# Inverse turned by VectorE, stick-breaking sums as two rounded products, and a new order of steps in two transformer blocks

### What does this kernel compute?

```python
# second block, gated delta rule, chunks of C = 128
lower = jnp.where(strict, jnp.einsum('bhncd,bhnsd->bhncs', k_beta, k) * decay, 0.0)
rhs = jnp.concatenate([v * beta[..., None], k_beta * jnp.exp(g)[..., None]], axis=-1)
sol = lax.linalg.triangular_solve(lower, rhs, left_side=True, lower=True, unit_diagonal=True)

# second block, stick-breaking attention
z = jnp.einsum('bqhd,bkhd->bhqk', qb, k).astype(jnp.float32) * scale
log_1m = jnp.where(strict, jax.nn.log_sigmoid(-z), 0.0)
log_stick = lax.cumsum(log_1m, axis=3, reverse=True) - log_1m
a = jnp.where(strict, jnp.exp(jax.nn.log_sigmoid(z) + log_stick), 0.0)

# first block, attention with a window of one block back, and sinks
s = jnp.where(mask[None, :, None, None], s, -1e30)
m = jnp.maximum(jnp.max(s, axis=-1, keepdims=True), sink)
e = jnp.exp(s - m)
probs = (e / (jnp.sum(e, axis=-1, keepdims=True) + jnp.exp(sink - m))).astype(v.dtype)
```

### Which lines change?

Block 2, inverse: the turned copy `tri` was made by TensorE transposes into PSUM and ScalarE copies. Now VectorE's transpose, which turns each 32x32 block, makes it after levels 0 to 4, when the matrix holds nothing outside diagonal blocks of up to 32. TensorE and ScalarE still turn it after level 5. The filling work between the lower and the upper product is in another order.

Block 2, stick-breaking sums: one fp32 product became two fp32r products, of the softplus values rounded by ScalarE (`sp_hi`) and of VectorE's remainder (`sp_lo`), with the constants -1 and 0 rounded once in layer 0 (`neg_r`). The split of the first embedding unit moves ahead, into slots 12 and 13.

Block 1: scores run two steps ahead instead of one, with a third buffer `sm`; convolution taps are spread as 3, 4 and then 5 per step, and some stand before the last rotation; the first three output blocks are normalized before the convolution's own normalization.

```diff
@@ -791,7 +792,6 @@
                                     last.then_inc(s["v_mm"], 1)
                                 if n >= 11:
                                     rotate(n - 10)
-                            rotate(4)
...
                             pe.wait_ge(s["conv_in"], CT)
+                            for j in range(3):
+                                tap(j)
+                            rotate(4)
+                            for j in range(3, 7):
+                                tap(j)
                             pe.wait_ge(s["v_tok"], 1)
                             scores(0)
+                            scores(1)
                             for m in range(PAIRS):
-                                if m + 1 < PAIRS:
-                                    scores(m + 1)
-                                for j in range(6 * m, min(6 * m + 6, TAPS)):
+                                for j in range(7 + 5 * m, min(12 + 5 * m, TAPS)):
                                     tap(j)
+                                if m + 2 < PAIRS:
+                                    scores(m + 2)
                                 turn(m)
                                 if m:
                                     values(m - 1)
...
                                 w = P if m < 4 else 2 * P
                                 dve.wait_ge(s["s_mm"], m + 1)
-                                if due(m - 1):
-                                    dve.wait_ge(s["prob"], 2 * m - 2)
+                                if due(m - 2):
+                                    dve.wait_ge(s["prob"], 2 * m - 4)
                                 for e in range(2):
                                     hd = m % 4 * 2 + e
-                                    v.tensor_tensor_reduce(sm[:, m % 2, e, 0:w], BK[m % 2][:, e * 256:e * 256 + w],
+                                    v.tensor_tensor_reduce(sm[:, m % 3, e, 0:w], BK[m % 2][:, e * 256:e * 256 + w],
                                                            c("band")[:, 2 * P - w:2 * P], -HD ** -0.5,
                                                            negsink[:, hd:hd + 1], ALU.add, ALU.min,
                                                            negm[:, 2 * m + e:2 * m + e + 1])\
...
                             scale(0)
+                            scale(1)
                             for m in range(PAIRS):
-                                if m + 1 < PAIRS:
-                                    scale(m + 1)
+                                if m + 2 < PAIRS:
+                                    scale(m + 2)
...
                                             .then_inc(s["ln_ready"], 1)
+                            dve.wait_ge(s["o_root"], 1)
+                            v.reciprocal(ss[:, 1, 0:3], ss[:, 1, 0:3]).then_inc(s["dve_step"], 1)
+                            dve.wait_ge(s["dve_step"], st.up("dve_step"))
+                            for b in range(NB - 1):
+                                norm_o(b)
...
-                            dve.wait_ge(s["o_root"], 1)
-                            v.reciprocal(ss[:, 1, 0:3], ss[:, 1, 0:3]).then_inc(s["dve_step"], 1)
-                            dve.wait_ge(s["dve_step"], st.up("dve_step"))
-                            norm_o(0)
-                            norm_o(1)
-                            norm_o(2)
...
+                PIECES, READS = 10, 9
+                BLOCKS32 = 4
...
+                    return "eg_ready", t + 1
+
+                def tri_count(t, lv, hd):
+                    if lv > BLOCKS32:
+                        return "tri_turned", 2 * t + hd + 1
+                    return "tri_ready", 2 * ((BLOCKS32 + 1) * t + lv) + hd + 1
...
+                def dve_turn(dve, s, t, lv, hd):
+                    if lv:
+                        dve.wait_ge(s["inv_ready"], turn(t, lv, hd) + 1)
+                    else:
+                        dve.wait_ge(s["tri0"], 2 * t + hd + 1)
+                        if t:
+                            dve.wait_ge(s["u_mm"], turn(t - 1, LEVELS, hd) + 1)
+                    nc.vector.transpose(tri[hd][:, :, :].rearrange("p b f -> p (b f)"),
+                                        tri_t[t % 2][hd][:, :, :].rearrange("p b f -> p (b f)"))\
+                        .then_inc(s["tri_ready"], 1)
...
                         nc.vector.tensor_tensor(x[:, :, :], x[:, :, :], view(DB[hd]), ALU.subtract)\
                             .then_inc(s["inv_ready"], 1)
+                        if lv <= BLOCKS32:
+                            dve_turn(dve, s, t, lv, hd)
...
-                        ins = nc.tensor.matmul(bank[:, at_ + (jb - kb) * P:at_ + T - kb * P],
-                                               c("neg_tri" if jb == kb else "neg_one"), sp_b[:, OFF[jb]:OFF[jb + 1]],
-                                               start=False, stop=(jb == NB - 1), skip_group_check=True)
+                        for sp in (sp_hi, sp_lo):
+                            ins = nc.tensor.matmul(bank[:, at_ + (jb - kb) * P:at_ + T - kb * P],
+                                                   neg_r[:, int(jb > kb), :], sp[:, OFF[jb]:OFF[jb + 1]], start=False,
+                                                   stop=(jb == NB - 1 and sp is sp_lo), skip_group_check=True)
...
                         pe_sb_logits(pe, s, hd)
                     if k == 2:
-                        pe.wait_ge(s["z_sp"], 3 * hd + 3)
+                        pe.wait_ge(s["sp_low"], hd + 1)
...
+                    if k == 1:
+                        act.wait_ge(s["z_sp"], 3 * hd + 3)
+                        nc.scalar.activation(sp_hi[:, :], sp_b[:, :], ACT.Copy).then_inc(s["sp_high"], 1)
...
+                def dve_sb_low(dve, s, phase):
+                    hd, k = divmod(phase, 4)
+                    if k == 2:
+                        dve.wait_ge(s["sp_high"], hd + 1)
+                        nc.vector.tensor_tensor(sp_lo[:, :], sp_b[:, :], sp_hi[:, :].bitcast(F32), ALU.subtract)\
+                            .then_inc(s["sp_low"], 1)
...
                         pe_pre(pe, s, 0, i)
                     pe_sb(pe, s, 0)
                     for i in range(3, PIECES):
-                        if i == 10:
-                            pe_idle(DB[0], 0, 14)
                         pe_pre(pe, s, 0, i)
+                    pe_idle(DB[0], 0, 14)
                     pe_sb(pe, s, 1)
                     for t in range(GT):
                         for lv in range(1, LEVELS + 1):
                             slot = t * LEVELS + lv - 1
                             more = t + 1 < GT
                             pe_lower(pe, s, t, lv)
-                            if slot < 15:
-                                pe_sb(pe, s, slot + 2)
-                            if lv == 6 and more:
-                                pe_pre(pe, s, t + 1, 10)
-                            pe_upper(pe, s, t, lv)
                             if t and lv == 1:
                                 pe_out(pe, s, t - 1, 0)
                             if t and 2 <= lv <= 4:
                                 pe_new(pe, s, t - 1, lv - 1)
                             if more and lv <= 5:
                                 pe_pre(pe, s, t + 1, 2 * lv - 2)
-                            if lv < LEVELS:
-                                pe_turned(pe, s, t, lv)
+                            if slot < 15:
+                                pe_sb(pe, s, slot + 2)
+                            pe_upper(pe, s, t, lv)
                             if t and 2 <= lv <= 4:
                                 pe_out(pe, s, t - 1, lv - 1)
+                            if more and lv <= 5:
+                                pe_pre(pe, s, t + 1, 2 * lv - 1)
+                            if BLOCKS32 < lv < LEVELS:
+                                pe_turned(pe, s, t, lv)
                             if more and lv == LEVELS:
                                 if t:
                                     pe.wait_ge(s["s_state"], 6 * t)
                                 else:
                                     pe.wait_ge(s["eg_ready"], 1)
                                 pe_idle(BK[2], 0, 8)
-                            if more:
-                                pe_pre(pe, s, t + 1, 2 * lv - 1)
                         if not more:
                             pe_idle(BK[0], 0, 4)
                         pe_uw(pe, s, t)
...
                     act_sb(act, s, st, 0)
                     act_eg(act, s, st, 0)
                     act_sb_late(act, s, st, 0)
-                    act_tri0(act, s, st, 0)
                     act_sb(act, s, st, 1)
+                    act_sb_late(act, s, st, 1)
                     for t in range(GT):
                         for lv in range(1, LEVELS + 1):
                             slot = t * LEVELS + lv - 1
...
                                 act_sb(act, s, st, slot + 2)
                             if lv == 2 and more:
                                 act_dec(act, s, st, t + 1, 0)
-                            if lv < LEVELS:
```

(70 more changed lines are left out.)

### What does the profiler show before the change?

One profiled execution on the slowest core, in us unless ns is written; L12 is line 12 of the kernel. 1 busy time (PEld: TensorE's weight loads), 2 busy tenths in 40 slices (PEclk: granted clock), 3 DMA queues, 4 the chain that ended last, 5 costly groups with the idle time before them and its releaser, 6 DMA issues. The chain is left out here.

```text
span 4011.0 us, 47153 instructions
## 1 busy us (share of the span) xinstructions
PE 3862.0 (96%) x18062; PEld 3085.2 (77%) x18062; DVE 2293.3 (57%) x3153; ACT 1544.4 (39%) x2245; POOL 507.6 (13%) x366
## 2 busy tenths in 40 slices
PE   8999989999999998999989999999999999999997
PEld 6888658888788875888877678788877767878886
DVE  5455756445544475644567653675576664375656
ACT  3224643223322365322343544343343454443333
POOL 1001721000100064100020012200010002220002
PEclk9999989999999998999999999999999999999999
DMA  4333203333233320233332100122233110022232
GB/s 149 97 97 110 63 16 97 98 96 111 86 98 97 105 84 11 92 95 97 103 102 79 43 17 1 48 95 96 99 102 105 58 37 1 6 79 95 95 100 79
DMA packets 87021, 315.03 MB, mean 79 GB/s; under 512 B 10016, under 2 KB 10400, under 8 KB 86176
## 3 DMA queue, kind: packets, MB, share of 16 engines
q1 hardware_dynamic: 83664, 302.43, 23.4%
q10 hardware_dynamic: 3152, 9.74, 0.8%
HBM read 307.94 MB, written 2.10 MB: 77 GB/s over the span
## 5 line engine op out<-in xcount | busy, mean ns | idle before, releaser
L383 ACT ACTIVATE wh<-raw 128x1024 fp32r<-128x1024 f32 x564 | 597.5, 1059 | 1629.7 <-PE ps L403 1317.4
L401 PE MATMUL ps<-xh,wh 128*128 128x512 f32 x2336 | 917.8, 393 | 16.9 <-DVE xl L466 10.3
L402 PE MATMUL ps<-xl,wh 128*128 128x512 f32 x2336 | 910.6, 390 | 0.0
L403 PE MATMUL ps<-xh,wl 128*128 128x512 f32 x2336 | 910.4, 390 | 0.0
L387 DVE TENSOR_TENSOR wl<-raw,wh 128x1024 fp32r<-128x1024 f32 x564 | 695.1, 1232 | 191.0 <-ACT wh L383 190.2
L401 PEld LDWEIGHTS ps<-xh,wh 128*128 128x128 f32 x2336 | 439.8, 188 | 113.3 <-issue 19.8
L402 PEld LDWEIGHTS ps<-xl,wh 128*128 128x128 f32 x2336 | 439.8, 188 | 93.8 <-issue 3.6
L403 PEld LDWEIGHTS ps<-xh,wl 128*128 128x128 f32 x2336 | 439.5, 188 | 91.9
L401 PE MATMUL ps<-fh,wh 128*128 128x512 f32 x1016 | 397.1, 391 | 4.0 <-DVE wl L387 4.0
L402 PE MATMUL ps<-fl,wh 128*128 128x512 f32 x1016 | 395.4, 389 | 0.0
L403 PE MATMUL ps<-fh,wl 128*128 128x512 f32 x1016 | 395.3, 389 | 0.0
(11 more groups left out here) (468 smaller groups left out, 5617.2 us busy)
## 6 DMA issues: line engine op xcount, KB each, us to landing
raw<-in_w SPq DMA_DIRECT2D x564, 512.0 KB, 3.5
con<-in_consts SPq DMA_DIRECT2D x1, 2053.5 KB, 14.2
h<-in_x SPq DMA_DIRECT2D x4, 512.0 KB, 7.1
p_t<-in_p ACTq DMA_DIRECT2D x4, 512.0 KB, 4.2
w1k<-in_w1c ACTq DMA_DIRECT2D x2, 1024.0 KB, 4.8
w1v<-in_w1c ACTq DMA_DIRECT2D x2, 1024.0 KB, 7.2
out<-h SPq DMA_DIRECT2D x8, 256.0 KB, 2.1
dup_k<-roped ACTq DMA_DIRECT2D x8, 128.0 KB, 3.5
```

Source lines behind the costliest of these rows:

```text
L383: nc.scalar.activation(wh[k % 2][:, :], raw[k % 4][:, :], ACT.Copy).then_inc(s["w_hi"], 1)
L401: nc.tensor.matmul(DB[k % 2][:, :], a, hi(q), start=(q == order[0]), stop=False)
L402: nc.tensor.matmul(DB[k % 2][:, :], a, lo(q), start=False, stop=False)
L403: last = nc.tensor.matmul(DB[k % 2][:, :], b, hi(q), start=False, stop=(q == order[-1]))
```

### How fast was the old version?

| | before |
|---|---|
| time, median of 3 runs | 4013.84 us (4010.78 to 4013.84) |
| the profiled execution | 4012.73 us, span 4011.0 us |
| TensorE (PE) busy | 3862.0 us, 96% |
| VectorE (DVE) busy | 2293.3 us, 57% |
| ScalarE (ACT) busy | 1544.4 us, 39% |
| GpSimd (POOL) busy | 507.6 us, 13% |
| mean granted TensorE clock | 0.983 |

### Did it help?

The edit hardly moved the run time (-0.33%).

The changed kernel takes 4000.96 us (median of 7 runs, 3992.25 to 4005.42) against 4013.07 us (4010.64 to 4013.84): ratio 0.9967, 95% interval [0.9956, 0.9979]. It is 12 us faster where 42 were forecast, and outside the stated range.

A forecast was written before the change was run, and what follows sets the result against it. The prediction took TensorE to bound the kernel in block 2's mixing stage. Its terms, 28 - 7 + 14 - 5 + 12 = 42 us, gave likeliest 3972 us, range 3948 to 3996; faster by over 0.2% had chance 0.93.

The forecast's parts named there:

- thirty sets of TensorE transposes: Block 2's inverse: turns after levels 1 to 4 and the first turn leave TensorE, about 0.93 us each, 28 us saved.
- 7 of new waits: Block 2's inverse: VectorE's turns make the second head's lower product wait, above all in the third group; 7 us given back.
- 14 from the sums: Block 2's stick-breaking sums: two fp32r products instead of one fp32 save 1.8 us per head, times 8 heads, 14 us.
- 10 from block 1: Block 1: convolution taps and earlier normalization fill two TensorE waits of 12.2 and 10.4 us; 10 us gained.
- 2 from an earlier weight split: The weight split made earlier was taken to gain 2 us, counted together with block 1's 10 as 12.
- the new order hides most, and I give back 5 us: Block 2's sums: a ScalarE copy and VectorE subtraction lengthen their path some 2.7 us, mostly hidden; 5 us given back.
- The danger that the prediction named as the strongest: Block 2: VectorE turns take 2 us, fp32r sums save nothing; 39 us lost against 28 gained, about 4025 us; slower 0.04.
- the two waits that were to shrink: Block 1, over two layers: TensorE's waits for the normalized output, 12.2 us, and the rotated query, 10.4 us.
- That the clock might recover: Block 1, around the two waits: the clock of 0.83 may recover somewhat; nothing counted for it.

### Why was the prediction wrong?

The prediction was 3972 us, a gain of 42 us: 28 from thirty sets of TensorE transposes less 7 of new waits, 14 from the sums less 5, 10 from block 1 and 2 from an earlier weight split. The kernel took 4000.96 us, 12.1 us less than before (4013.07). The mixing stage below is block 2's, once in each of its two layers, between the projections.

**The main cause.** Rounding the softplus values on ScalarE and taking the remainder on VectorE puts two steps, 1.27 and 1.80 us, between the softplus and the stick-breaking sums. TensorE has nothing left in its order of work ahead of the sums, waits 21.1 us there in all instead of 7.8, and runs at half clock behind the longer waits: the granted clock of the two mixing stages fell from 0.99 to 0.94. With the sums reading a tile that is ready before those two steps, the kernel took 3966.65 us, 34 us less than the change; it does the same work on every engine but leaves the remainder out of the sums, so it shows the price of the wait and is no replacement. With the sums as one fp32 product again and everything else of the change kept, it took 3972.07 us, and TensorE waited 2.9 us there.

**The step that failed** is "the new order hides most, and I give back 5 us" for the path to the sums. The path itself was sized about right, 2.7 us forecast and 3.1 measured (1.27 and 1.80), and so was the saving on TensorE: 12.7 us of busy time against 14, in kernels whose sums run mostly at full clock. In the changed kernel they ran in part at half clock, and were busy 32.3 us instead of 41.1, 8.8 less. The split of the sums as a whole costs 28.9 us (3972.07 to 4000.96) instead of bringing 9, so the give-back was about 42 us (28.9 and 12.7), and not 5. Of these, 34.3 (4000.96 to 3966.65) go with the wait; the other 7 or so aren't traced to a step. The new order did hide the wait for the softplus values themselves (2.9 us instead of 7.8 with one fp32 product), but not the two steps behind them.

Two things were missed. The order of VectorE's work sets the softplus at the end of one slot and the remainder at the start of the next, while TensorE reaches the sums up to 4.6 us too soon (in level 5 of the first group of heads). And the prediction counted nothing for the clock in this stage. It looked at the clock of block 1 alone, and before the change the mixing stages ran at 0.99 as a whole. But the trace before already had one slot in each layer in which TensorE waited 2.67 us for the softplus values; the twelve records of the sums behind it took 4.12 us, against 2.44 in a slot with a wait of 0.98, and the slot with the longer wait ran at 0.86 (0.99 was the mean that hid it):

```profile
2367.69 4.12 PE L1874 MATMUL ps<-sp_b,con 128*128 128x384 f32 x12 [2.67 <-DVE sp_b L1928]
...
2407.59 2.44 PE L1874 MATMUL ps<-sp_b,con 128*128 128x384 f32 x12 [0.98 <-DVE sp_b L1928]
```

```profile
2363.00:2375.40 12.40, 9.73 (x54) 7.89 (x54) 3.60 (x6) 6.95 (x10) 2.49 (x2) 0.86 0.00 0
```

**The clock.** After a wait of 2.38 us ahead of the sums in level 3 of the second group, the upper product of that level took 3.72 us, where the same product takes 1.95 at full clock, and the whole level 14.2 us; with the wait gone the level took 8.7 us at clock 1.00. With 12 and 20 matmuls of no use put into the waits of the first two heads the kernel took 3989.8 us, 11 us less than the change: two levels of the first group went from a clock of 0.72 and 0.88 to 1.00. The Trainium skill, TensorE: Matmul & The Clock Gate, section HAM oscillation — how this bites in real kernels, says that idle gaps of TensorE between bursts of matmuls bring its clock to half. These rows agree in kind: the two levels of granted speed are 2.4 and 1.2 GHz, and filling the gap kept the higher one.

**The turn by VectorE** came out about as forecast. One turn of 128x512 takes 0.71 us, where 0.69 was assumed, and the next product waited 9.2 us for it in all, where 7 were given back. The kernel with block 1's part alone took 3999.57 us, and with the turn, the new order and the earlier weight split added 3972.07 us: 27.5 us for these three together, which no run takes apart. The terms for them, 28 - 7 + 2, make 23. The danger that the prediction named as the strongest, a turn of 2 us and narrow fp32r products at fp32's pace, showed in neither: on 128 to 512 columns the two fp32r products took two thirds of the fp32 one's busy time (25.8 of 38.4 us). The Trainium skill, VectorE: DVE Perf Modes, section The three transpose paths, says that VectorE turns 32x32 blocks only; the change keeps TensorE for the turn after level 5 and so fits it.

**Block 1** brought 12.5 us by itself (4012.06 to 3999.57) where 10 were forecast, but only in part in the way told, so that the good size is partly luck. Of the two waits that were to shrink, the one for the rotated query, 10.4 us, went. The wait for the normalized output, 12.2 us, did not shrink: it became a wait of 12.5 us of the first output unit for the convolution's remainder, as the normalization of the convolution now comes last. TensorE's waits there for the embedding, the normalized output or the remainder, the rotated query and the probabilities went from 43.6 to 35.7 us in all, 7.9 less, and the clock rose, in a stretch of 40 us of the first layer from 0.83 to 0.91. That the clock might recover was said and not counted.

So the parts are 12.5, 27.5 and -28.9 us. They add up to the measured gain by construction, as each kernel is measured against the next: 11.1 us from the kernel before (4012.06 us in the runs of the experiments), or 12.1 from its 4013.07 beside the change.

### What carries over to other kernels?

A cut in an engine's own work is worth its length only if the inputs of what is left still come in time. Before a product is split into a rounded part and a remainder, place the two extra steps in the timeline against the moment at which TensorE gets there. And where TensorE is at full clock with hardly an idle gap, don't price a new gap by its length alone: in this kernel, gaps of up to 4.6 us cost about twice their length (an estimate from 34.3 us of time for 18.2 us of waits). Look in the trace before for such a gap, and read what follows it. If a gap can't be taken away, matmuls of no use in it are worth trying.

### What did the runs show of the hardware?

Unexpected was the size of what a gap costs: taking 18.2 us of waits away shortened the kernel by 34 us, and filling gaps with 64 more records per stage, without any other change, by 11. A level with a single wait of 2.38 us ran at a mean clock of 0.76. The low clock isn't the same in each place and execution: the changed kernel spread over 13 us (3992.25 to 4005.42) where the kernel before spread over 3.2 in as many runs, and the same level with the same wait was 14.2 us long in one layer and 12.8, at 0.87, in the other.

The last 30 us of the mixing stages have a low clock of their own. In the kernel before they ran at 1.00 in both layers, after the change at 0.84 and 0.89. With VectorE's turn and the new order but one fp32 product for the sums they ran at 0.94 and 0.83:

```profile
2515.30:2545.30 30.00, 22.97 (x117) 17.68 (x116) 23.90 (x41) 11.04 (x18) 5.84 (x5) 0.94 0.06 18
3464.60:3494.60 30.00, 24.52 (x110) 19.21 (x110) 22.66 (x39) 11.12 (x18) 5.95 (x5) 0.83 0.05 18
```

So this loss doesn't need the split of the sums. With block 1's part alone it was 0.94 in one layer and 1.00 in the other, so it can appear without the turn too; what brings it about stays open.
